# Fetching the small tables after the LoRA weights, and computing the decays after the second half's modulation

## The chip, the core and the metric

The kernel runs on one core of a Trainium2 chip, as one launch. The metric is the device time of that launch in microseconds (us). Three runs of the kernel before took 2458.69, 2462.95 and 2466.59 us; the median is 2462.95 us. All data are float32, and the profile counts two TensorE records for each float32 matmul instruction of the program.

## The reference, cut to what matters

The program computes a two-layer diffusion-style block followed by a second two-layer block. The change lies in the first 70 us, in layer 0 of the first block. This is what is computed there:

```python
mod_l = (silu(c) @ ada_w[l] + ada_b[l])            # and mod_c from c_ctx; 6 chunks of 1024
h_l = modulate(rmsnorm(x, norm1_g[l]), mod_l[:, 0], mod_l[:, 1])
h_c = modulate(rmsnorm(xc, norm1_g[l]), mod_c[0], mod_c[1])
# mla_retention_mixer
z_c = h_c @ w_in ; z_l = h_l @ w_in                # 512 rows x 1024 by 1024 x 2464
q = (rmsnorm(cq, q_norm_g) @ w_uq) ; kv = (rmsnorm(ckv, kv_norm_g) @ w_ukv)
q = rmsnorm(q, qn_g) ; k = rmsnorm(k, kn_g)        # head gains of 96 numbers; then rotary on 32 of them
lg_f = log1p(-exp2(lg_f_raw)) ; lg_b = log1p(-exp2(lg_b_raw))   # 8 heads each
intra_decay = where(mask, exp(diff * log_gamma), 0)             # retention, and its q, k and chunk decays
```

The "decays" are functions of the 16 numbers `lg_f` and `lg_b` and of a table of lengths. They are first used in the retention, the rotations and head gains in the q and k stages, all of them after the first columns of `z`.

## The kernel before, in words

Each engine has a program of its own, written out by hand in the order in which it runs; the engines meet through semaphores. There is no scheduler: an instruction stands where the code of its engine (`scalar_open`, `vector_open`, `tensor_z` and so on) puts it, and one that waits holds up everything behind it on its engine.

**Weights.** SyncE streams all large weights through a ring of six slots of 1 MB (tile `weights`, semaphores `slot0_loaded` to `slot5_loaded`). The first slots hold `ada_w` for the units 0, 2 and 1 of the modulation (a unit is 512 columns, two slots), then come the first `w_in` slot, `ada_w` for unit 3 (two slots), the second `w_in` slot, and so on. A slot is refilled when TensorE has begun to use the slot behind it (`weights_used`).

**Small tables.** GpSimd issues the other loads in `pool_start`: the norm vectors, then the four row tiles of x and ctx (`x_rows`, 512 KB each), then seven small tables: `log_gamma` (two of 128 x 8), `decay_lengths` (128 x 8), `rope_mla` (128 x 64), `rope_ret` (128 x 128) and `head_gains` (two of 128 x 96). Four of the seven repeat one row of HBM on all 128 partitions. All seven count on one semaphore, `tables_loaded`, and nobody goes on before all of them have landed. GpSimd then waits for both halves of the modulated activations (`hT_from_vector`, `hT_from_scalar`), because the LoRA weights `w_uq` and `w_ukv` go into memory that is in use until then, and loads them in `pool_lora_weights`, followed by `lag` and `retention_lengths`.

**Opening.** TensorE forms the modulation units with `silu_c` (L222, `banks<-weights,silu_c`), turns the normed rows of x into columns (L537), and VectorE and ScalarE scale and shift these columns into `h_columns`: tiles k = 0 to 3 in half 0, k = 4 to 7 in half 1 (`modulate_half`, L620 on VectorE, L618 on ScalarE; at its end each writes one number at L800 to signal). TensorE begins `z = h @ w_in` with half 0 (`tensor_z`, part 0, row tiles t = 0 to 3), with the rest of the modulation in between, and goes on with half 1 (part 1). The result of row tile t stands in PSUM bank t. VectorE copies even tiles and ScalarE odd ones into `big` (L1073). TensorE can't begin columns 512 to 1023 of tile t before bank t is copied out.

**Decays.** `scalar_gamma` and `vector_gamma` are one chain that goes to and fro between ScalarE and VectorE: ScalarE waits for `tables_loaded`, loads a function table and takes a power (L1246); VectorE does five small operations beside ScalarE's next table load; ScalarE takes the logarithm (L1250); VectorE does six more (to L1285); ScalarE takes the exponential (L1253). At the end both engines wait for `decays_ready`. Before, this chain stands between the two halves: ScalarE runs it after half 0, VectorE after it has copied the third unit's rows (`rows(2)`, L557).

Of the kernel before, what the change touches and what calls it, by code (L numbers as in the profile page):

```python
# [27 lines left out]
P = 128  # L28
# [8 lines left out]
H = 8  # L37
Q_LORA, KV_LORA, NOPE, ROPE, V_DIM = 256, 128, 64, 32, 64
QK = NOPE + ROPE
# [99 lines left out]
class Kernel:  # L139
# [196 lines left out]
    def pool_start(self, Q):  # L336
        a, e = self.a, Q.engine
        at = 16
        for name, k in (("norm1_g", 16), ("norm2_g", 16), ("s5_d", 8), ("mla_q_norm_g", 2), ("mla_kv_norm_g", 1)):
            e.dma_start(self.raw[at:at + k, 0, :], a[name].rearrange("a (k n) -> (a k) n", n=P))\  # L340
                .then_inc(self.sem("constants_loaded"), 16)
            at += k
        e.dma_start(self.raw[0:96, 1, :], a["ada_b"].rearrange("l (k n) -> (l k) n", n=P))\
            .then_inc(self.sem("constants_loaded"), 16)
        e.wait_ge(self.sem("slot0_loaded"), 16)
        for t in range(TT):
            src = a["x"] if t < TL else a["ctx"]
            r = (t % TL) * P
            e.dma_start(self.x[:, t, :], src[0, r:r + P, :]).then_inc(self.sem(f"x{t}_loaded"), 16)
        for j, name in enumerate(("ret_lg_f", "ret_lg_b")):  # L350
            e.dma_start(self.lgr[:, 0, j * H:(j + 1) * H], a[name].to_broadcast([P, H]))\
                .then_inc(self.sem("tables_loaded"), 16)
        for dst, name in ((self.dlen, "decay_lengths"), (self.rope_mla, "rope_mla"), (self.rope_ret, "rope_ret")):
            e.dma_start(dst[:], a[name]).then_inc(self.sem("tables_loaded"), 16)
        for j, name in enumerate(("mla_qn_g", "mla_kn_g")):
            e.dma_start(self.gains[:, j, :], a[name].to_broadcast([P, QK])).then_inc(self.sem("tables_loaded"), 16)

    def pool_lora_weights(self, Q):

        e = Q.engine  # L360
        for name in ("vector", "scalar"):
            e.wait_ge(self.sem("hT_from_" + name), Q.due("hT_from_" + name))
        for dst, name in ((self.w_uq, "mla_w_uq"), (self.w_ukv, "mla_w_ukv")):
            e.dma_start(dst, self.a[name][0].rearrange("(k p) n -> p k n", p=P)).then_inc(self.sem("lora_weights"), 16)
        for dst, name in ((self.lag, "lag"), (self.lengths, "retention_lengths")):
            e.dma_start(dst[:], self.a[name]).then_inc(self.sem("lags_loaded"), 16)

# [185 lines left out]
    def vector_open(self, V):  # L553
        def rows(i):
            n, rows, bank, buffer = self.OPEN_UNITS[i]
            V.engine.wait_ge(self.sem("psum_for_vector"), V.due("psum_for_vector"))
            V.engine.tensor_copy(self.ada_rows[:, buffer, :], self.ps[:, rows, :])\  # L557
                .then_inc(self.sem("vector_released"), 1)
            V.engine.wait_ge(self.sem("vector_released"), V.due("vector_released"))

        def columns(i):
            n, rows, bank, buffer = self.OPEN_UNITS[i]
            self.vector_ada_bias(V, 0, n, bank)

        rows(0)
        self.vector_vectors(V)
        columns(0)
        self.vector_open_rms(V)
        rows(1)
        columns(1)  # L570
        self.vector_open_scales(V, 0)
        self.modulate_half(V, 0)
        rows(2)
        self.vector_gamma(V)
        rows(3)
        columns(2)
        columns(3)
        self.vector_open_scales(V, 1)
        self.modulate_half(V, 1)

    def vector_open_scales(self, V, half):
        k = slice(4 * half, 4 * half + 4)
        for c in range(2):
            V.engine.scalar_tensor_tensor(self.normT[:, 0, 0, c, k], self.modT[:, 0, KT + 4 * half:KT + 4 * half + 4, c],
                                          1.0, self.colp[:, 16 + 4 * half:20 + 4 * half], ALU.add, ALU.mult)\
                .then_inc(self.sem("open_scales"), 1)
        V.engine.wait_ge(self.sem("open_scales"), V.due("open_scales", 2))
# [14 lines left out]
    def scalar_open(self, A):  # L602
        for half in range(2):
            A.engine.wait_ge(self.sem("open_scales"), A.due("open_scales", 2))
            self.modulate_half(A, half)
            if half == 0:
                self.scalar_gamma(A)

    def modulate_half(self, lane, half):
        s = lane.name == "scalar"  # L610
# [3202 lines left out]
```

## Time and profile before

| what | value |
|---|---|
| median of three runs | 2462.95 us |
| lowest, highest | 2458.69, 2466.59 us |
| the profiled execution | 2466.3 us |
| its span | 2464.3 us |
| TensorE matmul busy | 2321.7 us (94%) |
| VectorE busy | 1324.3 us (54%) |
| ScalarE busy | 423.3 us (17%) |
| GpSimd busy | 205.5 us (8%) |
| mean granted TensorE clock | 0.974 of full speed |
| bytes moved by DMA | 371.05 MB, mean 151 GB/s |

All stretches below are in us from the start of the span. The profiled execution's own time is 2.0 us more than its span and 3.35 us above the median of the three runs, within their spread. In the profile a TensorE clock of 1.00 is 2.4 GHz and one of 0.50 is 1.2 GHz. In a row, the words in brackets say how long the engine had been idle before and what ended that; when an instruction waits for several things, the profile names the one that came last among those that it can see.

### The profile page before, as it was taken

How to read it: one execution, taken by the hardware profiler on the slowest of the kernel's cores; microseconds unless marked ns; L12 is line 12 of the kernel's file. 1: busy time of each engine (PE TensorE's matmuls, PEld its weight loads, DVE VectorE, ACT ScalarE, POOL GpSimd, SP SyncE). 2: the span in 40 equal slices, each digit the busy share in tenths (PEclk: the TensorE clock that was granted, in tenths of full speed). 3: DMA queues.
4: the chain of work that ended last, by engine and by line, in shares of the span. 5: the costliest groups of instructions: out<-in, count | busy, mean ns of one | idle time of the engine just before them, and what ended most of it. 6: DMA issues, size and time to landing. Idle time of an engine off the chain costs nothing.

```text
span 2464.3 us, 27851 instructions
## 1 busy us (share of the span) xinstructions
PE 2321.7 (94%) x10818; PEld 1515.9 (62%) x10818; DVE 1324.3 (54%) x2569; ACT 423.3 (17%) x933; POOL 205.5 (8%) x396
## 2 busy tenths in 40 slices
PE   7999889999999976899999999889999999988998
PEld 3445554444444443468678866658867876656885
DVE  2136743286464039134548763358767775147775
ACT  2122532001011025210001101321101110132110
POOL 1000001205546020000001000000000000000000
PEclk9999999999999986999999999999999999999999
DMA  7546303324444239534556554325455554614543
GB/s 279 203 151 236 137 18 83 90 69 154 154 150 156 88 100 378 168 123 141 160 194 193 154 169 128 128 86 185 152 165 173 166 159 146 187 35 154 169 139 102
DMA packets 253506, 371.05 MB, mean 151 GB/s; under 512 B 24838, under 2 KB 182016, under 8 KB 248640
## 3 DMA queue, kind: packets, MB, share of 16 engines
q1 hardware_dynamic: 235856, 332.30, 41.6%
q0 software_dynamic: 16752, 36.44, 4.6%
q8 instruction: 87, 1.43, 0.2%
q10 hardware_dynamic: 768, 0.53, 0.1%
q14 instruction: 43, 0.35, 0.0%
HBM read 345.10 MB, written 22.02 MB: 149 GB/s over the span
## 4 chain that ended last, share of the span: by engine, by line
PE 82%; DVE 11%; issue 2%; ACT 2%; DMA 1%; POOL 1%; SPq 0%; DVEq 0%; ACTq 0%; POOLq 0%
PE banks L222 73%; DMA weights<-in_ada_w 1%; PE banks L2734 1%; PE banks L3346 1%; PE banks L1381 1%; PE banks L447 1%; DVE big L2822 1%; PE banks L2084 1%; POOL big L1828 1%; PE banks L3332 0%; PE banks L2497 0%; PE banks L1059 0%; PE banks L1415 0%; DVE normed_rows L1682 0%; DVE big L2809 0%
## 5 line engine op out<-in xcount | busy, mean ns | idle before, releaser
L222 PE MATMUL banks<-weights,big 128*128 128x256 f32 (+4 forms) x2128 | 576.9, 442 | 11.3 <-DVE big L1073 9.4
L222 PE MATMUL banks<-weights,h_columns 128*128 128x256 f32 (+4 forms) x1664 | 537.5, 478 | 13.7 <-issue 5.5
L222 PEld LDWEIGHTS banks<-weights,big 128*128 128x128 f32 (+2 forms) x2128 | 339.9, 185 | 207.6 <-issue 139.1
L222 PEld LDWEIGHTS banks<-weights,h_columns 128*128 128x128 f32 x1664 | 317.0, 193 | 212.5 <-issue 154.2
L222 PE MATMUL banks<-h_columns,weights 128*128 128x512 f32 (+1 forms) x1024 | 338.9, 491 | 4.2 <-ACTq L2522 2.4
L222 PEld LDWEIGHTS banks<-h_columns,weights 128*128 128x128 f32 x1024 | 195.6, 193 | 133.7 <-issue 115.0
L222 PE MATMUL banks<-big 128*128 128x256 f32 x1040 | 235.6, 383 | 15.2 <-DVE big L2809 8.2
L222 PEld LDWEIGHTS banks<-big 128*128 128x128 f32 x1040 | 199.5, 192 | 44.8 <-issue 8.9
L2856 DVE TENSOR_TENSOR big<-banks,big 128x256 f32<-128x256 f32 x308 | 130.2, 423 | 91.5 <-PE banks L222 85.9
L2150 POOL DMA_DIRECT2D s_inside<-kernel_lags x256 | 127.4, 506 | 42.9 <-ACT statistics L2134 40.6
L222 PE MATMUL banks<-normed_rows,big 128*128 128x384 f32 (+2 forms) x384 | 119.7, 447 | 2.8 <-issue 1.9
L2644 DVE TENSOR_TENSOR normed_rows<-weights 128x384 f32<-128x384 f32 x120 | 67.0, 558 | 100.9 <-PE banks L222 98.5
L2897 POOL DMA_DIRECT2D row_vectors<-in_ln_g x6 | 3.3, 544 | 1313.5 <-DVE statistics L2944 947.5
L2822 DVE TENSOR_TENSOR big<-weights 128x1024 f32<-128x1024 f32 x87 | 106.6, 1225 | 3.0
L2822 DVE TENSOR_TENSOR big<-weights,big 128x1024 f32<-128x1024 f32 x86 | 105.3, 1225 | 2.9
L222 PEld LDWEIGHTS banks<-normed_rows,big 128*128 128x128 f32 (+1 forms) x384 | 62.5, 177 | 44.4 <-issue 3.4
L222 PE MATMUL banks<-big,h_columns 128*128 128x256 f32 x352 | 83.3, 379 | 0.0
L222 PE MATMUL banks<-weights,silu_c 128*32 128x512 f32 x384 | 58.6, 721 | 24.5 <-DMA weights<-in_ada_w 21.6
L760 DVE TENSOR_TENSOR normed_rows<-banks,row_vectors 128x512 f32<-128x512 f32 x16 | 11.1, 692 | 125.4 <-PE banks L222 125.2
L906 DVE TENSOR_SCALAR normed_rows<-banks 128x512 f32<-128x512 f32 x32 | 22.1, 692 | 101.2 <-PE banks L222 100.7
L2644 DVE TENSOR_TENSOR normed_rows<-weights,normed_rows 128x384 f32<-128x384 f32 x120 | 67.0, 558 | 4.2
L1073 DVE COPY big<-banks 128x512 f32<-128x512 f32 (+5 forms) x50 | 31.4, 629 | 70.1 <-PE banks L222 59.2
(482 smaller groups left out, 2255.1 us busy)
## 6 DMA issues: line engine op xcount, KB each, us to landing
weights<-in_mlp_w SPq DMA_DIRECT2D x52, 1024.0 KB, 5.4
weights<-in_ada_w SPq DMA_DIRECT2D x48, 1024.0 KB, 8.6
weights<-in_ffn_w_gate SPq DMA_DIRECT2D x44, 1024.0 KB, 5.4
weights<-in_ffn_w_up SPq DMA_DIRECT2D x44, 1024.0 KB, 5.5
weights<-in_ffn_w_down SPq DMA_DIRECT2D x48, 768.0 KB, 4.3
weights<-in_w_out SPq DMA_DIRECT2D x12, 1024.0 KB, 6.1
weights<-in_mlp_w SPq DMA_DIRECT2D x16, 768.0 KB, 4.4
weights<-in_w_in SPq DMA_DIRECT2D x16, 768.0 KB, 4.4
```

Source lines behind the costliest of these rows:

```text
L222: ins = T.engine.matmul(out, lhsT, rhs, start=start, stop=stop)
L447: ins = T.engine.matmul(self.ps[:, bank, 2 * j:2 * j + 2], self.ada_rows[:, n % 2 if buffer is None else buffer, j * P:(j + 1) * P], self. ...
L1073: return (lane.engine.copy if lane.name == "scalar" else lane.engine.tensor_copy)(out, in_)
L1381: ins = e.matmul(self.ps[:, n % 2, c0:TOK], self.qkT[0:QK, h % 2, 0, t * P:(t + 1) * P], self.qkT[0:QK, h % 2, 1, c0:TOK], start=True, sto ...
L1828: e.dma_start(self.b_bar[half, c, q::4, :], src).then_inc(s, 16)
L2084: ins = T.engine.transpose(self.ps[:, b, j * P:(j + 1) * P], self.ends_t[:, c, g, :], self.ident[:, :])
L2150: e.dma_start(dst, src).then_inc(self.sem("inside_stored"), 16)
L2644: V.engine.tensor_tensor(out, in0, in1, ALU.subtract).then_inc(self.sem("down_sums"), 1)
L2734: ins = T.engine.transpose(self.ps[:, 7, o:o + P], self.hidden_rows[:, t, f * P:(f + 1) * P], self.ident[:, :])
L2822: V.engine.tensor_tensor(out, in0, in1, ALU.subtract).then_inc(self.sem("weight_sums"), 1)
L2856: e.tensor_tensor(out, self.ps[:, b, 0:256], other, ALU.add).then_inc(self.sem(name), 1)
L3346: ins = e.matmul(out, self.zT[:, h0 + j, t * P:(t + 1) * P], self.zT[:, 12 + g:16:2, 0:keys], start=True, stop=True)
```

## The change

Two things are moved, and nothing is added or taken away. The seven small loads leave `pool_start` and stand in `pool_lora_weights`, behind the two LoRA weights and ahead of `lag` and `retention_lengths`. The chain of the decays leaves its place between the halves and stands behind half 1 on both engines.

```diff
@@ pool_start
             e.dma_start(self.x[:, t, :], src[0, r:r + P, :]).then_inc(self.sem(f"x{t}_loaded"), 16)
-        for j, name in enumerate(("ret_lg_f", "ret_lg_b")):
-            e.dma_start(self.lgr[:, 0, j * H:(j + 1) * H], a[name].to_broadcast([P, H]))\
-                .then_inc(self.sem("tables_loaded"), 16)
-        for dst, name in ((self.dlen, "decay_lengths"), (self.rope_mla, "rope_mla"), (self.rope_ret, "rope_ret")):
-            e.dma_start(dst[:], a[name]).then_inc(self.sem("tables_loaded"), 16)
-        for j, name in enumerate(("mla_qn_g", "mla_kn_g")):
-            e.dma_start(self.gains[:, j, :], a[name].to_broadcast([P, QK])).then_inc(self.sem("tables_loaded"), 16)
@@ pool_lora_weights
         for dst, name in ((self.w_uq, "mla_w_uq"), (self.w_ukv, "mla_w_ukv")):
             e.dma_start(dst, self.a[name][0].rearrange("(k p) n -> p k n", p=P)).then_inc(self.sem("lora_weights"), 16)
+        for j, name in enumerate(("ret_lg_f", "ret_lg_b")):
+            e.dma_start(self.lgr[:, 0, j * H:(j + 1) * H], self.a[name].to_broadcast([P, H]))\
+                .then_inc(self.sem("tables_loaded"), 16)
+        for dst, name in ((self.dlen, "decay_lengths"), (self.rope_mla, "rope_mla"), (self.rope_ret, "rope_ret")):
+            e.dma_start(dst[:], self.a[name]).then_inc(self.sem("tables_loaded"), 16)
+        for j, name in enumerate(("mla_qn_g", "mla_kn_g")):
+            e.dma_start(self.gains[:, j, :], self.a[name].to_broadcast([P, QK])).then_inc(self.sem("tables_loaded"), 16)
@@ vector_open
         self.modulate_half(V, 0)
         rows(2)
-        self.vector_gamma(V)
         rows(3)
         columns(2)
         columns(3)
         self.vector_open_scales(V, 1)
         self.modulate_half(V, 1)
+        self.vector_gamma(V)
@@ scalar_open
             self.modulate_half(A, half)
-            if half == 0:
-                self.scalar_gamma(A)
+        self.scalar_gamma(A)
```

Line numbers after the change are lower by one in this part of the file: L1073 is L1072 there, L1246 is L1245.

ScalarE (ACT), from the modulation of half 0 to the first copies of `z`, in the kernel before:

```order
L618 ACTIVATE h_columns<-banks,modulation,norm_scale 128x256 x4
L800 COPY statistics<-identity 128x1
L1246 ACT_TABLE_LOAD
L1246 ACTIVATE log_gamma<-log_gamma 128x16
L1250 ACT_TABLE_LOAD
L1250 ACTIVATE log_gamma<-log_gamma 128x16
L1253 ACT_TABLE_LOAD
L1253 ACTIVATE decays<-decays 128x64
L618 ACTIVATE h_columns<-banks,modulation,norm_scale 128x256 x4
L800 COPY statistics<-identity 128x1
L1073 COPY big<-banks 128x512 x2
```

The same stretch of ScalarE in the changed kernel:

```order
L617 ACTIVATE h_columns<-banks,modulation,norm_scale 128x256 x4
L799 COPY statistics<-identity 128x1
L617 ACTIVATE h_columns<-banks,modulation,norm_scale 128x256 x4
L799 COPY statistics<-identity 128x1
L1245 ACT_TABLE_LOAD
L1245 ACTIVATE log_gamma<-log_gamma 128x16
L1249 ACT_TABLE_LOAD
L1249 ACTIVATE log_gamma<-log_gamma 128x16
L1252 ACT_TABLE_LOAD
L1252 ACTIVATE decays<-decays 128x64
L1072 COPY big<-banks 128x512 x2
```

The six instructions of the decays have moved past the second four modulations and now stand right ahead of the first copies of `z` (row tiles 1 and 3).

VectorE (DVE), from the end of the decays to the first copies of `z`, before:

```order
L1285 TENSOR_TENSOR decays<-log_gamma,decay_lengths 128x64
L557 COPY ada_rows<-banks 128x512
L496 TENSOR_TENSOR modulation<-banks,ada_bias 128x8 x2
L584 SCALAR_TENSOR_TENSOR norm_scale<-modulation,vectors_as_columns 128x4 x2
L620 TENSOR_SCALAR h_columns<-banks,norm_scale,modulation 128x256 x4
L800 COPY statistics<-identity 128x1
L1073 COPY big<-banks 128x512 x2
```

And now, from the end of the modulation of half 1:

```order
L799 COPY statistics<-identity 128x1
L1260 TENSOR_SCALAR log_gamma<-log_gamma 128x16
L1263 TENSOR_SCALAR log_gamma<-log_gamma 128x16
L1265 TENSOR_SCALAR log_gamma<-log_gamma 128x16
L1267 TENSOR_TENSOR log_gamma<-log_gamma 128x16
L1269 RECIPROCAL log_gamma<-log_gamma 128x16
L1272 TENSOR_TENSOR log_gamma<-log_gamma 128x16
L1274 TENSOR_TENSOR log_gamma<-log_gamma 128x16
L1276 SCALAR_TENSOR_TENSOR log_gamma<-log_gamma 128x16
L1283 COPY log_gamma_of_pairs<-log_gamma 64x8 x2
L1284 TENSOR_TENSOR decays<-log_gamma,decay_lengths 128x64
L1072 COPY big<-banks 128x512 x2
```

VectorE's eleven instructions of the decays stand in front of the copies of row tiles 0 and 2; after half 0 it now goes from the third unit's rows (L557) straight to the fourth's.

GpSimd (POOL), from the last rows of x to the LoRA weights and what follows, before:

```order
L349 DMA x_rows<-in_ctx 128x1024 x2
L351 DMA log_gamma<-in_ret_lg_f 128x8
L351 DMA log_gamma<-in_ret_lg_b 128x8
L354 DMA decay_lengths<-in_decay_lengths 128x8
L354 DMA rope_mla<-in_rope_mla 128x64
L354 DMA rope_ret<-in_rope_ret 128x128
L356 DMA head_gains<-in_mla_qn_g 128x96
L356 DMA head_gains<-in_mla_kn_g 128x96
L364 DMA row_vectors<-in_mla_w_uq 128x2x768
L364 DMA normed_rows<-in_mla_w_ukv 128x1024
L366 DMA lag<-in_lag 128x768
```

And in the changed kernel:

```order
L349 DMA x_rows<-in_ctx 128x1024 x2
L357 DMA row_vectors<-in_mla_w_uq 128x2x768
L357 DMA normed_rows<-in_mla_w_ukv 128x1024
L359 DMA log_gamma<-in_ret_lg_f 128x8
L359 DMA log_gamma<-in_ret_lg_b 128x8
L362 DMA decay_lengths<-in_decay_lengths 128x8
L362 DMA rope_mla<-in_rope_mla 128x64
L362 DMA rope_ret<-in_rope_ret 128x128
L364 DMA head_gains<-in_mla_qn_g 128x96
L364 DMA head_gains<-in_mla_kn_g 128x96
L366 DMA lag<-in_lag 128x768
```

The seven tables have moved past the wait for both halves and past the 1.25 MB of LoRA weights, on the same queue. The orders of TensorE and of SyncE are the same in both kernels.

## Rows read from the trace of the kernel before

**Rows 1.** The page: shares of the chain that ended last.

```profile
PE 82%; DVE 11%; issue 2%; ACT 2%; DMA 1%; POOL 1%; SPq 0%; DVEq 0%; ACTq 0%; POOLq 0%
```

**Rows 2.** The chain, first 260 us: start us, us, what.

```profile
6.61 23.60 DMA weights<-in_ada_w
```

**Rows 3.** Windows: us, busy us by engine, granted PE clock, DMA share, GB/s.

```profile
19.00:24.00 5.00, 2.62 (x12) 0.92 (x12) 1.86 (x5) 2.00 (x6) 0.00 (x0) 1.00 1.02 222
22.00:23.00 1.00, 1.00 (x8) 0.00 (x0) 0.76 (x2) 0.10 (x1) 0.00 (x0) 1.00 0.24 16
24.00:29.00 5.00, 4.81 (x30) 3.88 (x29) 3.19 (x8) 0.55 (x2) 0.00 (x0) 1.00 1.04 398
```

**Rows 4.** DMA issues, first 35 us: KB each, us from issue to landing.

```profile
head_gains<-in_mla_qn_g POOLq DMA_DIRECT2D x1, 48.0 KB, 11.2
head_gains<-in_mla_kn_g POOLq DMA_DIRECT2D x1, 48.0 KB, 13.1
```

**Rows 5.** DMA issues, 12.1 to 12.5 us: the first w_in slot.

```profile
weights<-in_w_in SPq DMA_DIRECT2D x1, 1024.0 KB, 20.8
```

**Rows 6.** Timeline, 7 to 42 us: start us, us, engine, line, what [idle before].

```profile
12.11 5.13 SPq L312 DMA_DIRECT2D weights<-in_w_in  x1
...
12.57 0.53 POOL L356 DMA_DIRECT2D head_gains<-in_mla_kn_g  x1
...
20.41 1.06 ACT L597 ACTIVATE normed_rows<-x_rows 128x1024 f32<-128x1024 f32 x1 [0.96 <-DMA x_rows<-in_ctx]
...
27.75 1.06 PE L222 MATMUL banks<-weights,silu_c 128*32 128x512 f32 x8
...
30.25 1.86 PE L222 MATMUL banks<-weights,silu_c 128*32 128x512 f32 x8 [1.44 <-DMA weights<-in_ada_w]
...
30.55 0.19 ACT L800 COPY statistics<-identity 128x1 f32<-128x1 f32 x1
...
32.25 0.69 DVE L557 COPY ada_rows<-banks 128x512 f32<-128x512 f32 x1 [1.64 <-PE banks L222]
...
33.20 5.67 PE L222 MATMUL banks<-weights,h_columns 128*128 128x512 f32 x8 [1.09 <-DVE ada_rows L557]
...
37.42 0.26 ACT L1253 ACTIVATE decays<-decays 128x64 f32<-128x64 f32 x1
...
40.88 0.69 DVE L557 COPY ada_rows<-banks 128x512 f32<-128x512 f32 x1 [4.83 <-PE banks L222]
```

**Rows 7.** Windows: the low clock of the opening, two later waits, the later stream.

```profile
33.20:37.22 4.02, 4.02 (x5) 1.81 (x6) 1.84 (x10) 2.59 (x3) 0.00 (x0) 0.50 1.05 387
...
60.00:65.00 5.00, 5.00 (x13) 2.20 (x12) 0.00 (x0) 0.58 (x1) 0.00 (x0) 1.00 1.03 396
...
1653.30:1656.60 3.30, 0.01 (x1) 0.03 (x1) 2.96 (x7) 2.83 (x6) 0.00 (x0) 1.00 0.25 81
1656.60:1664.00 7.40, 7.39 (x34) 6.54 (x35) 7.16 (x8) 0.00 (x0) 0.00 (x0) 1.00 0.06 7
2129.58:2133.00 3.42, 1.11 (x51) 0.92 (x44) 0.36 (x1) 0.00 (x0) 0.00 (x0) 1.00 1.00 344
2133.00:2139.83 6.83, 5.70 (x9) 2.98 (x10) 0.00 (x0) 0.00 (x0) 0.00 (x0) 0.50 1.06 376
```

**Rows 8.** DMA issues, 54 to 56 us.

```profile
weights<-in_w_in SPq DMA_DIRECT2D x1, 1024.0 KB, 10.1
...
normed_rows<-in_mla_w_ukv POOLq DMA_DIRECT2D x1, 512.0 KB, 7.1
```

**Rows 9.** Timeline, 54 to 60 us.

```profile
54.78 0.37 SPq L312 DMA_DIRECT2D weights<-in_w_in  x1
...
55.03 0.55 POOL L364 DMA_DIRECT2D normed_rows<-in_mla_w_ukv  x1
...
58.29 0.69 DVE L1073 COPY big<-banks 128x512 f32<-128x512 f32 x1 [4.65 <-PE banks L222]
```

**Rows 10.** Timeline of TensorE, 65 to 72 us: columns 512 to 1023 of tile 0.

```profile
70.27 1.98 PE L222 MATMUL banks<-weights,h_columns 128*128 128x512 f32 x4
```

## The prediction

> **What bounds the kernel now.** I read the page first. TensorE carries 82% of the chain that ended last and DMA 1% [rows 1]; the reader is to see that a microsecond counts only if TensorE waits for it. The chain in order of time gives the place where it does: until 30.2 us the chain is one transfer, the sixth `ada_w` slot, 23.60 us long [rows 2]. So the opening is bound by DMA, and what follows by TensorE. The windows by time then show what the DMA engines do in the opening. They are full, at 398 GB/s between 24 and 29 us. Between 19 and 24 us the share is full as well, but only 222 GB/s move, and between 22 and 23 us 16 GB/s [rows 3]. This is when the seven tables land: the last rows of x are there at 20.4 us, and the second head gain, issued at 12.57 us, lands 13.1 us later, at 25.7 us [rows 4, 6]. The timeline shows the two places where TensorE waits for the stream: the second half of the third unit at 30.25 us, 1.44 us late, and the first matmul of `z` at 33.20 us, 1.09 us late [rows 6].
>
> **The first matmul of z.** The profile names VectorE's copy at L557 as its releaser. That is doubtful: in the code this matmul waits for its slot, its bank and half 0, and bank 0 is given free by the modulation, before that copy. The slot was issued at 12.11 us and landed 20.8 us later, at 32.9 us [rows 5, 6], which fits as well. I take the slot.
>
> **Part 1: the tables leave the opening.** Five us at 398 instead of 222 GB/s would have moved 880 KB more, which is 2.2 us of the stream. The tables' own bytes are 48 KB for each gain [rows 4] and, by their shapes in float32, 64 and 32 KB for the rotations and 4 KB for each of three: 204 KB, another 0.5 us. So all weight slots behind them can land about 2.7 us earlier. The sixth slot then lands at 27.5 us, before TensorE is done with the fifth (27.75 + 1.06 = 28.8 us), and the `w_in` slot at 30.2 us. What is late next is half 0: ScalarE signals it at 30.55 + 0.19 = 30.74 us, and its chain (rows of x, squares, roots, turning) hangs on x, which is ahead of the tables in the queue. So `z` begins at 30.8 instead of 33.20 us: 2.4 us gained. If the wait is for L557 after all, that copy can follow half 0 on VectorE at 30.7 us and take 0.69 us, `z` begins near 31.6 us, and the gain is 1.6 us.
>
> On top of this stands the clock. Around 30.4 us the granted clock falls to 0.50, that is 1.2 GHz, and from 33.20 to 37.22 us TensorE works at it all the time [rows 7], so 2.0 us of full-speed time are lost. Right before it fell, TensorE had been idle for 1.44 us [rows 6]. With the sixth slot early this idle time is gone, and the clock may stay at 2.4 GHz: then the gain is 2.4 + 2.0 = 4.4 us. Or the low stretch stays where it is and the 2.4 us are filled with work at half speed: 1.2 us. I take the middle, 2.8 us, and keep both ends.
>
> **Part 2: the decays leave the gap between the halves.** This gains nothing. VectorE's next copy (`rows(3)`, L557) waited for TensorE until 40.88 us, three microseconds after the chain had ended at 37.42 + 0.26 = 37.68 us [rows 6]. Nor does the order add or drop a function table load: three are in the chain in either place.
>
> **Part 3: the tables and the decays behind half 1.** I work in the times of before; the whole stretch shifts with half 1. GpSimd issues `w_ukv` at 55.03 us, which lands at 62.1 us [rows 8, 9]. The seven tables are issued right behind it, 0.53 us each, and come out of the same queue after it; the stream is as full then as in the opening, with 396 GB/s from 60 to 65 us [rows 7]. In the opening the last table landed 25.7 - 20.4 = 5.3 us after the transfer ahead of them. With this, `tables_loaded` is complete at 62.1 + 5.3 = 67.4 us. Bounds: their bytes alone take 0.5 us, which gives 62.6 us; and if the second gain, issued behind the others at 58.8 us, again needs 13.1 us from issue, 71.9 us.
>
> ScalarE can't begin before that. In the old place the chain took from half 0's end at 30.74 us to 37.68 us, 6.9 us, of which 0.7 us was VectorE copying L557 (32.25 to 32.94 us) ahead of the chain's first step there [rows 6]; that copy is not in the way any more, so 6.2 us. The decays are ready at 73.6 us. Only then come VectorE's copies of tiles 0 and 2 and ScalarE's of tiles 1 and 3; the first was made at 58.29 us before [rows 9]. With its 0.69 us bank 0 is free at 74.4 us. TensorE wants it at 70.27 us [rows 10], so a wait of 4.1 us is added. With the bounds of the landing it is 0 (the bank is free at 69.6 us) to 8.6 us. The banks behind it cost no wait of their own: TensorE's work on tile 0, of which the first four records take 1.98 us [rows 10], outlasts ScalarE's copy of tile 1, and so on. The next `w_in` slot, issued at 54.78 us, lands at 64.9 us [rows 8, 9]; 2.7 us more is 67.6 us and still hidden.
>
> A rule of the Trainium skill speaks against taking the tables as this late. The page "DMA: Bandwidth & Descriptors", section "Anatomy of one DMA — SWDGE (gpsimd) path", fits a transfer with a fixed 2.0 us plus its bytes at 436 GB/s. By it the last table is there about 2 us after its issue, so with or just behind `w_ukv`, and no wait comes of it. In the opening the row shows 13.1 us for 48 KB, but on a queue that held 2 MB of x; the rule isn't refuted for the new place. It is the first rival below.
>
> The new wait leaves TensorE idle for 4.1 us, and that can cost clock. From 1653.30 us it was idle for 3.30 us and the clock stayed at 1.00, after it too; between 2129.58 and 2133 us it was busy for only 1.11 us, and the clock was 0.50 for 6.83 us, which is 3.4 us of work at full speed [rows 7]. I take half of that, 1.7 us.
>
> The Trainium skill's page "TensorE: Matmul & The Clock Gate", section "HAM oscillation — how this bites in real kernels", says that a wait for data of this kind halves the clock each time. The two rows show that here it does so only sometimes; by the page alone the term would be 3.4 us.
>
> **The sum.** -2.8 (opening) + 4.1 (wait for bank 0) + 1.7 (clock) = +3.0 us on the profiled execution's 2466.3 us (span 2464.3 us): 2469.3 us. That execution lay 3.35 us above the median of the runs, so the median goes from 2462.95 to about 2466. The three runs differ by 7.9 us. About 0.3%, 7.4 us, is what a measurement of this kernel can tell from no change; so the forecast is "no change", with a small loss in it.
>
> **Rivals.**
> *The tables land with the LoRA weights.* Their bytes are few, and nothing in the later window shows a transfer slower than its bytes. Then the wait is 0 and only the opening counts: 2466 - 5.8 = 2460 us, with the clock kept 2458.6 us. Against it stand the full stream at that time [rows 7] and the 5.3 us of the opening.
> *The tables land late, and the wait is long.* One mechanism: the broadcast gains hold the queue as in the opening, behind 1.25 MB of LoRA weights; with 71.9 us for the landing, TensorE waits 8.6 us, the clock falls for a stretch (3.4 us), and the opening gives only 1.2 us. Sum +10.8 us: 2474 us. It decides as slower as soon as the wait is over 6.8 us, which is a landing later than 70.1 us. For it speaks the 13.1 us row, against it that part of the 13.1 us was the wait behind x.
> *The change doesn't relieve the opening.* If the hole of 22 to 23 us has another cause (the stream's own refill), it stays, the tables' bytes give 0.5 us at most, and the wait comes on top: -0.5 + 4.1 + 1.7 = +5.3, 2468 us. For it: nearly nothing moves in the hole, while the stream still has slots to fetch [rows 3]. Against it: it begins and ends with the gains' landing.
>
> **How the numbers follow.** Forecast 0.52, early tables 0.20, late tables 0.14, opening not relieved 0.14. Faster by over 0.3% needs -7.4 us, which none of the sums reaches; the early case with a lucky clock later on gets near: 0.05 in all. Slower by over 0.3%: 0.10 of the late case, 0.03 of the last, 0.03 of the forecast's tail: 0.16. The rest, 0.79, is no change. The range goes from the early case, 2459, to near the late case, 2472; this holds the forecast's own bounds too.
>
> **What would show it.** In the changed profile: the DMA share full and near 400 GB/s all through 19 to 30 us; `z` starting at 30.8 us, with a clock of 1.00 or 0.50 there; the three table loads of ScalarE after half 1, the first of them late, with the tables' landing as its releaser; VectorE's first copy of `z` at about 71 us (before's 73.7 less 2.4) instead of 58.3; and one TensorE gap of about 4 us before the second columns of tile 0. The forecast is wrong if that gap is missing or above 7 us, or if `z` starts after 32 us.

## The result, and the profile after

The changed kernel takes 2469.74 us (median of 22 runs, 2459.78 to 2474.73), the kernel before 2463.2 us (median of 22 runs, 2455.23 to 2469.58). The ratio of the two sets of runs is 1.0022, with a 95% interval of 1.0012 to 1.0031: 5.4 us slower, 3.0 to 7.6 us. (The means lie 5.4 us apart, the medians 6.5 us; the text goes by the ratio.) In a second comparison the ratio was 1.0023 (1.0012 to 1.0034). The forecast was 2466 us, a loss of 3 us, and the range 2459 to 2472 us.

Windows of the changed kernel (us; busy us of PE, PEld, DVE, ACT, POOL with counts; granted clock; DMA share; GB/s). The first three answer to [rows 3], the fourth to the later stream in [rows 7]:

```profile
19.00:24.00 5.00, 2.47 (x11) 0.77 (x12) 1.75 (x4) 2.12 (x6) 0.00 (x0) 1.00 1.05 388
22.00:23.00 1.00, 0.83 (x4) 0.00 (x0) 0.62 (x3) 0.20 (x1) 0.00 (x0) 1.00 1.05 385
24.00:29.00 5.00, 5.00 (x27) 4.72 (x29) 2.56 (x6) 0.00 (x0) 0.00 (x0) 1.00 1.05 387
60.00:65.00 5.00, 5.00 (x13) 2.09 (x11) 0.00 (x0) 0.11 (x1) 0.00 (x0) 1.00 0.95 210
```

The hole of the opening is gone: 388 instead of 222 GB/s from 19 to 24 us. It has moved with the tables: from 60 to 65 us all queues together now move 210 instead of 396 GB/s, and both gains land in this stretch, at 62.8 and 64.8 us.

The opening in the timeline of the changed kernel, for [rows 6]:

```profile
26.91 1.71 PE L447 MATMUL banks<-sum_of_quarters,ada_rows 128*128 128x2 f32 x8
...
28.54 3.63 PE L222 MATMUL banks<-weights,silu_c 128*32 128x512 f32 x16
...
31.35 0.19 ACT L799 COPY statistics<-identity 128x1 f32<-128x1 f32 x1
32.10 3.70 PE L222 MATMUL banks<-weights,h_columns 128*128 128x512 f32 x8
```

Both halves of the third unit now run as one piece; neither waits. But the piece takes 3.63 us, where the same 16 records take 1.92 us later in this profile, so TensorE was at half speed here. The windows show a clock of 1.00 for this stretch, but only because the clock records of this profile begin at 32 us; the durations decide. In every profile of this program TensorE starts at half its later speed (eight `silu_c` records take 1.93 us at 21 us, and 1.06 us later on), and what differs is when the clock first rises. In the profile of before it had risen by 27.75 us and fell again near 30.4 us; here it rises at 32 us. `z` begins at 32.10 instead of 33.20 us and runs at full speed (3.70 us, before 5.67 us).

DMA issues of the changed kernel, 52 to 60 us (KB each, us from issue to landing), for [rows 8]:

```profile
normed_rows<-in_mla_w_ukv POOLq DMA_DIRECT2D x1, 512.0 KB, 7.0
...
head_gains<-in_mla_kn_g POOLq DMA_DIRECT2D x1, 48.0 KB, 9.1
...
decay_lengths<-in_decay_lengths POOLq DMA_DIRECT2D x1, 4.0 KB, 6.5
```

The timeline of the changed kernel behind half 1, for [rows 9, 10]:

```profile
51.98 0.54 POOL L357 DMA_DIRECT2D normed_rows<-in_mla_w_ukv  x1
...
55.69 0.54 POOL L364 DMA_DIRECT2D head_gains<-in_mla_kn_g  x1
...
64.89 1.28 ACT L1245 ACT_TABLE_LOAD   x1 [14.22 <-DMA head_gains<-in_mla_kn_g]
...
70.95 0.26 ACT L1252 ACTIVATE decays<-decays 128x64 f32<-128x64 f32 x1
71.24 1.20 ACT L1072 COPY big<-banks 128x512 f32<-128x512 f32 x2
71.29 1.42 DVE L1072 COPY big<-banks 128x512 f32<-128x512 f32 x2 [1.72 <-issue]
72.13 16.09 PE L222 MATMUL banks<-weights,h_columns 128*128 128x512 f32 x32 [4.86 <-DVE big L1072]
```

Read from above: `w_ukv` lands at 51.98 + 7.0 = 58.98 us and the second head gain at 55.69 + 9.1 = 64.8 us, 5.8 us later. Until then ScalarE is idle, for 14.22 us. The chain of the decays runs for 6.3 us; then all four copies of `z` are made at once; and TensorE has stood for 4.86 us. The clock in the gap and after it, in windows of the same kernel (the clock falls inside the gap, hence the mean of 0.74):

```profile
67.27:72.13 4.86, 0.00 (x1) 0.03 (x1) 2.17 (x10) 3.39 (x6) 0.00 (x0) 0.74 1.05 387
72.13:76.39 4.26, 4.26 (x5) 1.83 (x6) 1.43 (x3) 3.90 (x24) 0.00 (x0) 0.50 0.95 323
```

TensorE works for 4.26 us at 1.2 GHz, which costs 2.1 us. Gap and clock are 7.0 us together in this profile, 5.8 us in a second one (below).

### The profile page after: what moved, and what is told of

Read it like the earlier page. It is cut to its first block, busy times and chain, and to the rows that moved or that the text cites. A ratio compares the mean times of both kernels' runs of the same rounds, so it can differ in the third digit from the quotient of the medians.

```text
span 2469.1 us, 27851 instructions
## 1 busy us (share of the span) xinstructions
PE 2322.4 (94%) x10818; PEld 1515.1 (61%) x10818; DVE 1324.1 (54%) x2569; ACT 423.7 (17%) x933; POOL 205.7 (8%) x396
## 4 chain that ended last, share of the span: by engine, by line
PE 81%; DVE 11%; issue 2%; ACT 2%; POOL 1%; DMA 0%; DVEq 0%; ACTq 0%; POOLq 0%
PE banks L222 72%; PE banks L2733 1%; PE banks L1380 1%; PE banks L3331 1%; DVE big L2821 1%; PE banks L2083 1%; PE banks L447 1%; POOL big L1827 1%; PE banks L3345 1%; PE banks L2496 0%; PE banks L1058 0%; PE banks L1414 0%; DVE normed_rows L1681 0%; DVE big L2808 0%; DVE h_columns L747 0%
## 5 line engine op out<-in xcount | busy, mean ns | idle before, releaser
L222 PEld LDWEIGHTS banks<-normed_rows,big 128*128 128x128 f32 (+1 forms) x384 | 62.5, 177 | 44.0 <-issue 3.0
L222 PEld LDWEIGHTS banks<-big,h_columns 128*128 128x128 f32 x352 | 63.8, 190 | 7.0
```

The lines of the kernel that those rows point to most:

```text
L222: ins = T.engine.matmul(out, lhsT, rhs, start=start, stop=stop)
```

## The experiments

Every kernel was compared with the kernel before on the same chip. Ratios are to the kernel before, with their 95% interval. To compare profiles I use one instant: the first TensorE record on columns 512 to 1023 of tile 0, at 70.27 us in the profile of before [rows 10] and at 72.13 us after the change.

**before_again, before_third: the kernel before, profiled twice more.** No edit.

> The kernel before once more, for a second profile of the same program: how much the hole in the DMA rate (222 GB/s in 19 to 24 us), the start of z (33.2 us) and the low clock near 30 us vary from run to run. My guess: the hole is there again with a length of 1 to 2.5 us, z begins between 31.3 and 33.3 us, and the low clock of 30.39 to 37.22 us may be missing, so part of the opening's gain in the first comparison was this one profile's. Rival: the same within 0.3 us.

> The kernel before a third time, for its opening: the rate in 19 to 24 us was 222 and 309 GB/s, the start of z 33.2 and 30.9 us. If the slow one was the exception, about 310 GB/s and z at 30.9 to 31.6 us again; if both are common, anything between.

Measured: 309 and 295 GB/s from 19 to 24 us, and no low clock near 30 us in either. The guess for before_again was right in the missing low clock; `z` began at 30.88 us, below its 31.3 to 33.3 us. From the timeline of before_again, the start of `z`, the second slot of the fourth unit, and the second columns of tile 0:

```profile
30.88 3.67 PE L222 MATMUL banks<-weights,h_columns 128*128 128x512 f32 x8 [1.57 <-DMA weights<-in_w_in]
...
36.06 1.06 PE L222 MATMUL banks<-weights,silu_c 128*32 128x512 f32 x8 [0.52 <-DMA weights<-in_ada_w]
...
66.68 7.56 PE L222 MATMUL banks<-weights,h_columns 128*128 128x512 f32 x17
```

In before_third the two instants are 30.95 and 66.75 us. So the profile on which the prediction stood had an opening 3.6 us longer than two others of the same program: a longer hole, and on top of it the low clock. The prediction set that low clock beside TensorE's 1.44 us of idle time just before it; in before_again a wait of 1.57 us was followed by no fall, so the wait alone doesn't explain it, and what did is open. Against these two there are only two waits left for the tables' removal to take away, a part of the 1.57 us and the 0.52 us.

**decays_late: only the chain moved.** The tables stay in the opening.

```diff
@@ vector_open
         rows(2)
-        self.vector_gamma(V)
         rows(3)
...
         self.modulate_half(V, 1)
+        self.vector_gamma(V)
@@ scalar_open
-            if half == 0:
-                self.scalar_gamma(A)
+        self.scalar_gamma(A)
```

> The kernel before with only the decays' chain moved behind half 1; the seven tables stay in the opening. My theory (the loss comes from the tables landing late, not from where the chain stands): the chain runs from 53.7 to about 60 us, VectorE's first copy of z moves from 58.3 to about 60 us, TensorE asks for bank 0 only at 70.3 us, so it waits 0 us; the first turn of z's columns (84.1 us before, 88.2 us with the whole change) stays at 84.1 us; time 0 us against before, within 0.1%. Rival (the place of the chain costs): a gap on TensorE ahead of the second columns and +2 to +6 us.

Measured: 2465.25 us, ratio 1.0007 (0.9995 to 1.0018). Timeline of decays_late:

```profile
50.80 1.28 ACT L1245 ACT_TABLE_LOAD   x1
...
57.25 0.69 DVE L1072 COPY big<-banks 128x512 f32<-128x512 f32 x1 [1.71 <-issue]
...
67.32 1.99 PE L222 MATMUL banks<-weights,h_columns 128*128 128x512 f32 x4
```

The chain begins right behind half 1, the copy comes at 57.25 us, and TensorE has no gap. The place of the chain costs nothing that can be measured as long as its data are there. The copy was expected near 60 us and the turn of the columns at 84.1 us; both came about 3 us earlier, because the opening was short here too, with the tables in it. That is a third sign that the first profile's was not the ordinary one.

**gains_plain: the repeated source of the gains.** The head gains' values are replaced by rows of x, so this kernel computes something else; only its times are used.

```diff
-            e.dma_start(self.gains[:, j, :], a[name].to_broadcast([P, QK])).then_inc(self.sem("tables_loaded"), 16)
+            e.dma_start(self.gains[:, j, :], a["x"][0, 0:P, j * QK:(j + 1) * QK]).then_inc(self.sem("tables_loaded"), 16)
```

> The kernel before, but the two head gains are read from 128 rows of x (384 bytes each, another row for every partition) instead of one row of 384 bytes repeated on 128 partitions; the head gains' values are therefore those of x. This measures whether the repeated source makes the slow packets. Theory (it does): no hole in the DMA rate between 21 and 24 us (over 300 GB/s in each us), the second gain lands by 22.5 us instead of 25.7, z begins at 30.5 to 31.5 us instead of 33.2. Rival (small packets at the end of the GpSimd queue are slow whatever they read): the hole stays, landing at 24 us or later.

Measured: ratio 1.0000 (0.9991 to 1.0009), profile windows:

```profile
21.00:22.00 1.00, 0.51 (x4) 0.20 (x8) 0.17 (x1) 0.87 (x4) 0.00 (x0) 1.00 1.03 318
22.00:23.00 1.00, 1.00 (x8) 0.00 (x0) 0.69 (x2) 0.17 (x1) 0.00 (x0) 1.00 1.05 383
```

With another row of HBM for every partition there is no hole: the lowest rate in one us between 21 and 24 us is 318 GB/s, against 16, 87 and 66 in the three profiles of before, and the rate over 19 to 24 us is 353 GB/s, against 222, 309 and 295. So the slow part of the tables in the opening is the read of one row 128 times. The second gain landed at 22.6 us (22.5 expected, 25.7 before) and `z` began at 31.20 us, as expected. The whole kernel gained nothing over 10 runs: no cost of the hole can be measured in the total (the interval allows 2.2 us either way).

**tables_first: the tables ahead of the LoRA weights**, behind the same wait. The first line of the seven loads stands for all of them here and in the diffs below.

```diff
@@ pool_lora_weights, against the changed kernel
             e.wait_ge(self.sem("hT_from_" + name), Q.due("hT_from_" + name))
+        for j, name in enumerate(("ret_lg_f", "ret_lg_b")):
...
         for dst, name in ((self.w_uq, "mla_w_uq"), (self.w_ukv, "mla_w_ukv")):
...
-        for j, name in enumerate(("ret_lg_f", "ret_lg_b")):
...
```

> The whole change, but with the seven tables issued ahead of the two LoRA weights behind the same wait. My theory: the tables no longer stand behind 1.25 MB on their queue; issued from 51.3 us, the last one lands at about 58 to 60 us instead of 64.9 us, the chain ends at 64.5 to 66.5 us, bank 0 is free before TensorE asks for it at 67.3 us or within 0.5 us of that, no gap of 4.9 us, no low clock near 70 us. The first turn of z's columns comes at 81 us (3 us before before's 84.1), time -3 us against before. Rival (the broadcast gains alone are slow, whatever is ahead of them): landing after 62 us, a gap of over 2 us stays. Rival (the opening's gain is not real): 84 us or later.

**three_gate: the order of the change, but the decays wait for their own three tables.**

```diff
-    n_tables = 7 * 16
+    n_tables = 3 * 16
@@ pool_lora_weights: rope_mla, rope_ret and the two gains
-                .then_inc(self.sem("tables_loaded"), 16)
+                .then_inc(self.sem("head_tables"), 16)
@@ vector_queries
+        V.engine.wait_ge(self.sem("head_tables"), V.due("head_tables", 4 * 16))
         V.engine.wait_ge(self.sem("heads_scaled"), V.due("heads_scaled", TT))
```

> The whole change, but the decays wait only for the three tables they read (two of log_gamma, decay_lengths); rotations and gains have a semaphore of their own, for which VectorE waits ahead of the queries (past 110 us). The order on the queue is that of the change. If the broadcast gains (32 packets, the last landing 9.1 us after issue) make the wait, the three tables are there with the LoRA weights at about 59.5 us, the chain ends near 65.8 us, no gap on TensorE, first turn at 81 us, -3 us against before. If the LoRA weights ahead of them make it, the gap shrinks only a little, and the first turn comes at 86 us or later.

**tables_last: the tables behind lag and retention_lengths too**, 640 KB later on the queue.

```diff
@@ pool_lora_weights, against the changed kernel
+        for dst, name in ((self.lag, "lag"), (self.lengths, "retention_lengths")):
+            e.dma_start(dst[:], self.a[name]).then_inc(self.sem("lags_loaded"), 16)
         for j, name in enumerate(("ret_lg_f", "ret_lg_b")):
...
-        for dst, name in ((self.lag, "lag"), (self.lengths, "retention_lengths")):
-            e.dma_start(dst[:], self.a[name]).then_inc(self.sem("lags_loaded"), 16)
```

> The whole change, but the seven tables are issued behind lag and retention_lengths as well (640 KB more ahead of them). My theory (the wait for bank 0 is set by the landing of the last table plus 6.3 us of chain): 640 KB are about 1.6 to 3 us more on a queue that shares with the weights, the last table lands at 66.5 to 68 us instead of 64.9 us, the gap on TensorE grows from 4.9 to 6.5 to 8 us, first turn of z's columns at 90 to 91 us, and about +2 to +3 us against the change (+7 to +9 us against before). Rival (the chain's place or the clock sets it): no more than the change, +5 us against before.

**tables_in_gap: the tables when the stream has nothing to fetch.**

```diff
@@ pool_lora_weights, against the changed kernel
+        e.wait_ge(self.sem("slot5_loaded"), 32)
+        for j, name in enumerate(("ret_lg_f", "ret_lg_b")):
...
         for name in ("vector", "scalar"):
             e.wait_ge(self.sem("hT_from_" + name), Q.due("hT_from_" + name))
...
-        for j, name in enumerate(("ret_lg_f", "ret_lg_b")):
...
```

> The whole change, but the seven tables are issued when the sixth slot has landed a second time (about 41 us), when the stream has nothing to fetch until 52 us. My theory: all tables are there by 50 us, the chain runs from 50.7 to about 57 us, first copy of z at 57 us, no gap, opening as in the change (z begins at about 32.1 us at full clock), first turn at 81 us, -3 us against before. Rival (the opening's gain came from clock luck): first turn at 83 to 84 us. This is also the candidate that should beat both kernels, by 3 us or 0.12% over before.

**after_again: the changed kernel, a second profile.** No edit.

> The changed kernel once more, beside the others on the same chip and with a second profile. Theory (the wait for bank 0 and the low clock after it are part of the change, not of one execution): a gap of 4 to 6 us on TensorE ahead of the second columns, clock 0.50 behind it, offset +2 to +4 us at 200 us against the first profile of before, time +5 us (ratio 1.0012 to 1.0031). Rival (the gap is luck of that profile): a gap below 2 us or no fall of the clock, ratio 1.000 to 1.001.

The five versions from tables_first to after_again are, with the first profile of the change, one series: each has the chain in the same place and another landing of the last table that it waits for. What ScalarE waited, from half 1 to its first table load, and what TensorE waited for bank 0, from the timelines of the six kernels:

| kernel | ScalarE idle, us | TensorE gap, us | idle less gap | second columns at, us | ratio to before |
|---|---|---|---|---|---|
| tables_in_gap | 1.37 | 0 | | 65.52 | 0.9998 (0.9984 to 1.0012) |
| three_gate | 10.33 | 0.97 | 9.36 | 67.17 | 0.9984 (0.9973 to 0.9996) |
| tables_first | 10.83 | 1.47 | 9.36 | 67.73 | 1.0002 (0.9989 to 1.0015) |
| after_again | 13.53 | 4.16 | 9.37 | 71.01 | 1.0023 (1.0012 to 1.0034) |
| the change | 14.22 | 4.86 | 9.36 | 72.13 | 1.0022 (1.0012 to 1.0031) |
| tables_last | 15.13 | 5.76 | 9.37 | 71.50 | 1.0039 (1.0027 to 1.0052) |

The rows behind the table, three_gate first (its last releaser is `decay_lengths`, not a gain):

```profile
59.92 1.28 ACT L1247 ACT_TABLE_LOAD   x1 [10.33 <-DMA decay_lengths<-in_decay_lengths]
...
67.17 1.10 PE L222 MATMUL banks<-weights,h_columns 128*128 128x512 f32 x2 [0.97 <-DVE big L1073]
```

tables_first:

```profile
60.49 1.28 ACT L1245 ACT_TABLE_LOAD   x1 [10.83 <-DMA head_gains<-in_mla_kn_g]
...
67.73 0.67 PE L222 MATMUL banks<-weights,h_columns 128*128 128x512 f32 x1 [1.47 <-DVE big L1072]
```

tables_last:

```profile
64.27 1.28 ACT L1245 ACT_TABLE_LOAD   x1 [15.13 <-DMA head_gains<-in_mla_kn_g]
...
71.50 16.88 PE L222 MATMUL banks<-weights,h_columns 128*128 128x512 f32 x32 [5.76 <-DVE big L1072]
```

after_again:

```profile
63.77 1.28 ACT L1245 ACT_TABLE_LOAD   x1 [13.53 <-DMA head_gains<-in_mla_kn_g]
...
71.01 15.67 PE L222 MATMUL banks<-weights,h_columns 128*128 128x512 f32 x32 [4.16 <-DVE big L1072]
```

tables_in_gap:

```profile
50.36 1.28 ACT L1246 ACT_TABLE_LOAD   x1 [1.37 <-DMA head_gains<-in_mla_kn_g]
...
65.52 14.00 PE L222 MATMUL banks<-weights,h_columns 128*128 128x512 f32 x32
```

The difference is 9.36 or 9.37 us in all five that have a gap. Every microsecond by which the last table is late beyond 9.4 us behind half 1 is a microsecond on TensorE; in tables_in_gap, at 1.37 us, there is no gap. This says what the change's 4.86 us (4.16 us in after_again) are made of. With the wait for three tables instead of seven the gap was 0.97 us, so most of it is the four tables that the decays don't need, the gains above all: in the change `decay_lengths` landed at 60.1 us, the second gain 4.7 us later. The LoRA weights ahead of them on the queue matter as well: with the order turned round, the gap was 1.47 us. The two savings overlap and can't be added.

What was expected and missed: the last table of tables_first landed at 60.4 us (58 to 60 expected), and its gap was to be 0.5 us at most; three_gate's gap was to vanish; and tables_last's gap of 5.76 us fell short of 6.5 to 8, since its last table landed only 9.0 us after its issue. Above all, tables_first, three_gate, tables_in_gap and decays_after_z0 were each expected 3 us below the kernel before, for the relieved opening. By the ratios they came out at +0.5, -3.9, -0.5 and +0.5 us; only three_gate got there, and not by this place (below).

The order of the times follows that of the gaps, with one exception in three_gate (below).

The clock behind the gap, in windows of after_again:

```profile
66.85:71.01 4.16, 0.01 (x1) 0.03 (x1) 1.88 (x8) 2.69 (x6) 0.00 (x0) 1.00 1.05 380
71.01:72.22 1.21, 1.21 (x3) 0.65 (x4) 1.14 (x3) 0.85 (x4) 0.00 (x0) 1.00 1.05 394
72.22:75.64 3.42, 3.42 (x5) 1.35 (x4) 0.28 (x1) 3.40 (x25) 0.00 (x0) 0.50 1.02 355
```

Here it is 3.42 us at 1.2 GHz, a loss of 1.7 us beside the change's 2.1. In tables_last, after 5.76 us, the 32 records take 16.88 us, in tables_in_gap 14.00 us: a loss of 2.9 us. After gaps of 0.97 and 1.47 us no clock fell. Gap and clock together are 5.8 us in after_again, 7.0 us in the change and 8.6 us in tables_last; the whole kernels measured 5.7, 5.4 and 9.6 us above before, with intervals of 2 us and more to either side.

**decays_after_z0: the chain behind the copies.** The tables are as in the change.

```diff
@@ vector_z
                     self.side(V, "z0_from_")
+                    self.vector_gamma(V)
@@ scalar_z
                     self.side(A, "z0_from_")
+                    self.scalar_gamma(A)
                     self.scalar_lora_squares(A)
@@ vector_open, scalar_open
-        self.vector_gamma(V)
-        self.scalar_gamma(A)
```

> The whole change, but the chain of the decays stands behind the copies of the first 512 columns of z on both engines; the tables are issued as in the change. My theory (the chain itself isn't slow, it holds up the copies): the copies are made when TensorE has the sums, no gap ahead of the second columns, the chain runs in about 66 to 72.5 us beside TensorE's second columns, the LoRA squares end near 78 us instead of 73, before the first turn at 81 us needs nothing of them. First turn at 81 us, offset -3 us at 200 us; time -3 us against before if downstream clock falls average out. Rival (anything waiting for 14 us on ScalarE costs elsewhere): offset at 200 us above 0.

Measured: 2461.79 us, ratio 1.0002 (0.9991 to 1.0013). Timeline of decays_after_z0:

```profile
63.80 0.58 ACT L1070 COPY big<-banks 128x512 f32<-128x512 f32 x1 [6.28 <-PE banks L222]
...
64.63 1.28 ACT L1245 ACT_TABLE_LOAD   x1
65.49 14.00 PE L222 MATMUL banks<-weights,h_columns 128*128 128x512 f32 x32
...
70.68 0.26 ACT L1252 ACTIVATE decays<-decays 128x64 f32<-128x64 f32 x1
```

The last table lands 13.5 us after half 1 (53.98 + 8.5 = 62.5 us), as late as in after_again, the chain takes its six us, and TensorE doesn't notice, because nothing it needs stands behind the chain. So the loss needs both: the late tables, and the copies of `z` queued behind the wait for them.

**gap_and_after_z0: both cures.** tables_in_gap's loads and decays_after_z0's places.

> The whole change with both cures: the seven tables issued when the stream is idle (sixth slot landed a second time), the decays' chain behind the copies of the first 512 columns of z. No table is near the LoRA weights and no chain ahead of a copy. My theory, after the second profile of the kernel before (its opening was 3.6 us shorter than that of the first, with the same program): the opening gains 1 us over an ordinary execution of before, nothing else is gained; offset of -4.7 us at 200 us against the first profile, -1 us against the second; time -1 us against before (ratio 0.9990 to 1.0003) and -6 to -8 us against the change. Rival (the opening's gain is the full 3 us and the runs so far hid it): -3 us or more, ratio below 0.9985.

Measured: 2461.75 us, ratio 0.9999 (0.9989 to 1.0010), second columns at 65.57 us. That is 1.1 us earlier than before_again; the time shows no gain. The full 3 us of the rival are excluded only just (0.9989 is 2.7 us). No version beats the kernel before by more than a measurement can tell, with one doubtful case: three_gate at 0.9984 (0.9973 to 0.9996). Its second columns come 0.5 us later than in before_again, so nothing in the changed place accounts for 4 us. The granted clock could: its mean over the whole kernel is 0.9756 in the 12 runs of three_gate and 0.9740 in the 35 runs of before beside them, and 0.0016 of 2464 us is 3.9 us (an estimate from these figures). Whether the new order has anything to do with that clock, or whether it is luck, stays open.

## Why the forecast held, point by point

The measured 5.4 us lies in the forecast's range, and the mechanism of the loss is the one forecast: late tables, a held-up copy of bank 0, a gap on TensorE and the clock after it. The size was 2.4 us too low, by one term, the opening. The prediction's own signs say the same: the gap of 4.86 us was within "about 4 us" and below 7, but `z` started at 32.10 us, just past the 32 us that it had named as a sign of being wrong (31.68 us in after_again).

- **The opening is relieved: right against that profile, mis-sized for the kernel.** The hole went as forecast, and part 1 of `z` began at 48.09 instead of 51.15 us, 3.1 us earlier, where the sum had 2.8. But the sum was made against one execution whose opening was 3.6 us longer than in two other profiles. The step that failed is "I take the middle, 2.8 us": in the two other openings of before, part 1 of `z` began at 47.56 and 47.63 us. The six other versions with the tables moved had it at 46.38 to 47.08 us, 0.5 to 1.2 us earlier, and the changed kernel at 48.09 and 47.67 us, no earlier at all, since TensorE's clock first rose at 32.0 and about 31.3 us in its profiles. In the six others it had risen by 28.1 us, with the same instructions up to 44 us at least; so the late rise isn't a consequence of the moved code, and whether it is common in the changed kernel's other runs isn't known. With -0.5 to -1.2 us in place of -2.8 the forecast's own sum is +4.6 to +5.3 us, with 0 it is +5.8 us, and +5.4 was measured. That the profiled execution lay 3.35 us above the median was noted in the prediction, and subtracted once from the total; that this excess sat in the very stretch that the change relieves wasn't tested.
- **"0.3%, 7.4 us, is what a measurement can tell": too wide.** The comparison of 22 with 22 runs had an interval of 0.1% to either side, and it tells the loss from no change.
- **The first matmul of z waits for its slot: right.** before_again names the `w_in` slot as releaser. before_third names the copy at L557, as the first profile did, but its slot too had landed just before (12.18 + 18.5 = 30.7 us, `z` at 30.95 us). Where the slot is early, `z` begins 0.1 us after ScalarE's signal (31.05 after 30.76 + 0.19 us in three_gate), while the copy at L557 (30.86 to 31.55 us there) is still running; so it doesn't wait for that copy.
- **Moving the chain out of the gap between the halves gains nothing: right** (decays_late, no difference).
- **The tables land 5.3 us behind `w_ukv`: right**, 58.98 to 64.8 us is 5.8 us. By the Trainium skill's fixed 2.0 us plus bytes ("DMA: Bandwidth & Descriptors", "Anatomy of one DMA — SWDGE (gpsimd) path") the second gain would take 2.1 us, an estimate; it took 9.1 us here. In tables_in_gap, with the stream nearly idle and no LoRA weights ahead, the same transfer took 3.1 us; there the rule is nearly met.
- **The chain takes 6.2 us, bank 0 is late by 4.1 us: right**, 6.3 us and 4.86 (4.16) us. The series of six and decays_after_z0, which takes the gap away with the tables just as late, make it the cause.
- **Clock, 1.7 us: right**, 2.1 and 1.7 us, with some luck in the working: it was half of 3.4 us, and in that row of before [rows 7] TensorE was busy for only 5.70 of the 6.83 us, so its full price was 2.9 us. What the Trainium skill says of such waits ("TensorE: Matmul & The Clock Gate", "HAM oscillation — how this bites in real kernels") came true in both profiles of the change and in tables_last; after the waits of 0.97 and 1.47 us the clock stayed.
- **The rivals:** "tables land with the LoRA weights" fell with the 14.22 us; "land late", with 71.9 us, fell too: in its own frame the landing was 67.9 us. "The change doesn't relieve the opening" named the wrong cause, since gains_plain shows the hole to be the gains; but its sum, +5.3 us, is nearest to what was measured, since it too gives the opening next to nothing.

## What to carry to other kernels

A load moved off a busy stretch should be judged by what now waits for it and what stands behind that waiter: here 204 KB moved away from a full stream gained about a microsecond at most in the traces, and the copies of `z` queued behind its semaphore lost 4 to 5 us, and the clock after that 2 more. Give each consumer a semaphore of its own; one count over seven tables made the decays wait for four they never read (gap 0.97 us with a count over three, in three_gate). And before summing savings from one profiled execution, profile the same kernel again: the stretch that looks slow may be slow only in that one.

## What the runs showed of the hardware

- Reading one 384-byte row of HBM for all 128 partitions slows the DMA engines that all queues share. Between 21 and 24 us the lowest rate in one us was 16, 87 and 66 GB/s in the three profiles of before, and 318 GB/s with 128 distinct rows (gains_plain); over five us it was 222, 309 and 295 against 353 GB/s. So the effect also varies between runs of one program. The 210 GB/s in the change from 60 to 65 us fit the same cause, but no run with distinct rows was made there.
- TensorE starts at half its later speed in every profile (eight `silu_c` records take 1.93 us at 21 us, later 1.06 us). The first rise of its clock came by 28.1 us in eleven profiles and at 31.3 and 32.0 us in the two of the change, where it made 16 records take 3.29 and 3.63 us instead of 1.92 us.
- After waits of TensorE of 4.16, 4.86 and 5.76 us the clock fell to 1.2 GHz and cost 1.7, 2.1 and 2.9 us; after 0.97 and 1.47 us, and after one of 3.30 us elsewhere in the kernel before [rows 7], it didn't fall.
- The total of one program varies by over 10 us (2455.23 to 2469.58 in 22 runs), and profiles of it differ by 3.6 us after 51 us already, part of it the granted clock. With 6 to 22 runs of each version the intervals here are 2 to 3.5 us to either side, so a change of a microsecond in the opening, which a trace shows, is not to be found in the totals.
